# Delta inverse: transposes on VectorE, half-width inner products, and an earlier decay sum

### Which function is being tuned?

```python
m = jnp.where(strict, jnp.einsum("nbhid,nbhjd->nbhij", kb, kc) * decay, 0.0)
eye = jnp.eye(C, dtype=m.dtype)
t_inv = jnp.linalg.solve(eye + m, jnp.broadcast_to(eye, m.shape))
u = t_inv @ (vc * bc[..., None])
w = t_inv @ (kb * jnp.exp(G)[..., None])
```

### What was edited?

Four things are done. The fourth decay sum is issued on TensorE ahead of the key products, not behind them. The first X is transposed by VectorE (32x32 blocks within SBUF; the first X is zero outside its 2x2 diagonal blocks) and the identity is added by VectorE from SBUF; the 64 block products with the identity that did it on TensorE are gone in each direction. The inner products move the 32 columns that the mask keeps, not all 64, and the mask pass reads and writes 256 columns, not 512. VectorE's order changes with it: both key multiplications stand ahead of the first inverse, and those of the second direction, its first inverse and its transpose stand together behind the first mask pass.

```diff
                 log_decay(2)
+                log_decay(3)
...
                 token_products(2, kT, kT, range(NT))
-                log_decay(3)
-
-                def first_transposes(dr):
-
-                    pe.wait_ge(*s.gd_Xv(dr + 1))
-                    for g in (2 * dr, 2 * dr + 1):
-                        block_products(4 + g, X[:, g], None).then_inc(s.gd_xt.up, 1)
...
-                            mm = pe.matmul(bank[2 * dr + c][rows[k], CH * n:CH * (n + 1)], M[rows[c], g, 2 * u + k, :],
-                                           XT[rows[c], g, 2 * u + k, :], start=True, stop=True)
+                            mm = pe.matmul(bank[2 * dr + c][rows[k], CH // 2 * n:CH // 2 * (n + 1)], M[rows[c], g, 2 * u + k, :],
+                                           changing(XTpairs[rows[c], 8 * dr + n, k:k + 1, :], v, 1 - dr)[:, 0],
+                                           start=True, stop=True)
...
-                first_transposes(0)
                 for v in range(LEVELS):
                     level_in(0, v)
                     if v:
                         level_out(1, v - 1)
-                    else:
-                        first_transposes(1)
                     level_out(0, v)
...
                 def with_keys(g):
 
+                    v.wait_ge(*s.gd_kk(1))
                     v.wait_ge(*s.gd_Eb(g + 1))
...
-                def first_transposed(g):
-
-                    v.wait_ge(*s.gd_xt(g + 1))
-                    v.tensor_tensor(XT[:, g], bank[4 + g][:, :].rearrange("p (x n) -> p x n", n=CH), eye,
-                                    ALU.add).then_inc(s.gd_XT.up, 1)
+                def first_transposed(dr):
...
+                    v.wait_ge(*s.gd_Xv(dr + 1))
+                    v.transpose(flat(XT), flat(X)).then_inc(s.gd_xt.up, 1)
+                    v.wait_ge(*s.gd_xt(dr + 1))
+                    for g in (2 * dr, 2 * dr + 1):
+                        v.tensor_tensor(XT[:, g], XT[:, g], eye, ALU.add).then_inc(s.gd_XT.up, 1)
...
                 retention_means()
-                first_inverse(0)
                 for g in range(2):
                     with_keys(g)
-                    first_transposed(g)
-                first_inverse(1)
+                first_inverse(0)
+                first_transposed(0)
                 def masked_inner(dr, q):
 
                     v.wait_ge(*s.lv_mm1(2 * q + dr + 1))
+                    z = 2 ** (q + 1)
+                    kept = gmask(dr, 3 + q).rearrange("p x (s h z) -> p x s h z", h=2, z=z)[:, :, :, 1 - dr, :]
                     for c in range(2):
-                        v.tensor_tensor(T1pairs[:, 8 * dr:8 * dr + 8, c, :],
-                                        bank[2 * dr + c][:, :].rearrange("p (x n) -> p x n", n=CH),
-                                        gmask(dr, 3 + q), ALU.mult).then_inc(s.lv_T1.up, 1)
+                        v.tensor_tensor(T1half[:, 8 * dr:8 * dr + 8, c, :].rearrange("p x (s z) -> p x s z", z=z),
+                                        bank[2 * dr + c][:, 0:BW].rearrange("p (x s z) -> p x s z", x=8, z=z),
+                                        kept, ALU.mult).then_inc(s.lv_T1.up, 1)
...
                     else:
                         for g in (2, 3):
                             with_keys(g)
-                            first_transposed(g)
+                        first_inverse(1)
+                        first_transposed(1)
                     updated(0, q)
```

More of the change, by code:

```diff
@@ L84 @@
            "rt_tp": "gq_tp", "rt_T": "gq_T", "rt_yt": "gq_yt", "rt_y": "gq_y", "rt_rs": "gq_rs",
-           "u_mm": "gd_D", "u_ok": "gd_E", "qt_mm": "gd_M", "qt_ok": "gd_Eb", "gd_A": "gd_xt", "w_ok": "gd_ng", "w_mm": "gd_Xv",
+           "u_mm": "gd_D", "u_ok": "gd_E", "qt_mm": "gd_M", "qt_ok": "gd_Eb", "w_ok": "gd_ng", "w_mm": "gd_Xv",
            "rt_iv": "l2_ok"}
@@ L96 @@
     "cT_mm": 8, "cT_ok": 8, "l2_p": 4, "l2_sq": 1, "l2_rs": 1, "l2_ok": 1, "qk_mm": 4, "qk_ok": 4, "gl_mm": 1, "gl_ok": 1, "gl_e": 1,
-    "gd_ng": 2, "gd_D": 4, "gd_E": 4, "gd_Eb": 4, "gd_Em": 1, "gd_kk": 2, "gd_M": 4, "gd_Xp": 2, "gd_Xv": 2, "gd_xt": 4, "gd_XT": 4,
+    "gd_ng": 2, "gd_D": 4, "gd_E": 4, "gd_Eb": 4, "gd_Em": 1, "gd_kk": 2, "gd_M": 4, "gd_Xp": 2, "gd_Xv": 2, "gd_xt": 2, "gd_XT": 4,
     "gd_A": 4, "gd_R": 1, "gd_q": 2, "gd_k": 1, "qt_mm": 4, "qt_ok": 4,
@@ L465, in build_program @@
         rows = [slice(CH * c, CH * (c + 1)) for c in range(2)]
-        XTpairs, T1pairs = (area(at, 4 * NT, 2, CH) for at in (A_GQ + 2048, A_TR + 2048))
+        XTpairs = area(A_GQ + 2048, 4 * NT, 2, CH)
+        T1half = area(A_TR + 2048, 4 * NT, 2, CH // 2)
         def changing(x, v, second):
@@ L1176, in block_products @@
                         mm = pe.matmul(bank[b][rows[c], CH * x:CH * (x + 1)], left[rows[c], x, :],
-                                       ident[rows[c], rows[c]] if right is None else right[rows[c], x, :], start=True, stop=True)
+                                       right[rows[c], x, :], start=True, stop=True)
                     return mm
@@ L1182, in _, with inner_products @@
                 token_products(2, kT, kT, range(NT))
-                log_decay(3)
-                def first_transposes(dr):
-                    pe.wait_ge(*s.gd_Xv(dr + 1))
-                    for g in (2 * dr, 2 * dr + 1):
-                        block_products(4 + g, X[:, g], None).then_inc(s.gd_xt.up, 1)
-                def inner_products(dr):
+                def inner_products(dr, v):
                     for n in range(8):
@@ L1204, in outer_products @@
                         for c, k in ((0, 0), (1, 1), (0, 1), (1, 0)):
-                            right = T1pairs[rows[k], 8 * dr + n, c:c + 1, :]
                             mm = pe.matmul(bank[2 * dr + k][rows[c], at], X[rows[k], g, 2 * u + c, :],
-                                           changing(right, v, 1 - dr)[:, 0], start=True, stop=True)
+                                           T1half[rows[k], 8 * dr + n, c, :], start=True, stop=True)
                     mm.then_inc(s.lv_mm2.up, 1)
@@ L1235, in level_in @@
                         first_level(dr)
-                    inner_products(dr)
+                    inner_products(dr, v)
                     inverse_transposes(2 * dr, v)
                     inverse_transposes(2 * dr + 1, v)
-                first_transposes(0)
                 for v in range(LEVELS):
@@ L2835, in first_inverse, with flat @@
                     ins.then_inc(s.gd_Xv.up, 1)
-                def first_transposed(g):
-                    v.wait_ge(*s.gd_xt(g + 1))
-                    v.tensor_tensor(XT[:, g], bank[4 + g][:, :].rearrange("p (x n) -> p x n", n=CH), eye,
-                                    ALU.add).then_inc(s.gd_XT.up, 1)
+                def first_transposed(dr):
+                    def flat(x):
+                        return x[:, 2 * dr:2 * dr + 2].rearrange("p g x n -> p (g x n)")
+                    v.wait_ge(*s.gd_Xv(dr + 1))
[3 more added lines that the diff above has]
+                        v.tensor_tensor(XT[:, g], XT[:, g], eye, ALU.add).then_inc(s.gd_XT.up, 1)
                 def with_queries(g):
```

### What does the profiler show before the change?

One profiled execution on the slowest core, in us unless ns is written; L12 is line 12 of the kernel. 1 busy time (PEld: TensorE's weight loads), 2 busy tenths in 40 slices (PEclk: granted clock), 3 DMA queues, 4 the chain that ended last, 5 costly groups with the idle time before them and its releaser, 6 DMA issues. The chain is left out here.

```text
span 2134.5 us, 35847 instructions
## 1 busy us (share of the span) xinstructions
PE 2067.6 (97%) x14758; PEld 1716.1 (80%) x14758; DVE 1566.1 (73%) x2161; ACT 1147.7 (54%) x1541; POOL 143.4 (7%) x118
## 2 busy tenths in 40 slices
PE   8999899999999999998998999999999999999997
PEld 5887787888888888877877899788888888888886
DVE  4546765889567555447566667699999999999998
ACT  4253443333432222234644345588888888888886
POOL 0013520000000000000035100100000000000000
PEclk9999999999999999999999999999999999999999
DMA  6700034454155544413000544599999999999995
GB/s 264 266 26 2 3 122 158 178 217 173 65 222 195 199 189 193 171 62 116 23 1 4 218 179 158 211 395 384 372 383 374 396 377 385 377 378 383 372 421 198
DMA packets 68485, 470.12 MB, mean 220 GB/s; under 512 B 7712, under 2 KB 8672, under 8 KB 14048
## 3 DMA queue, kind: packets, MB, share of 16 engines
q1 hardware_dynamic: 62464, 441.62, 53.5%
q10 hardware_dynamic: 4704, 21.98, 2.6%
q0 software_dynamic: 1152, 4.19, 0.5%
HBM read 455.15 MB, written 12.62 MB: 219 GB/s over the span
## 5 line engine op out<-in xcount | busy, mean ns | idle before, releaser
L2476 DVE TENSOR_TENSOR wsp_l<-ring,wsp_h 128x1024 fp32r<-128x1024 f32 x528 | 643.0, 1224 | 48.3 <-ACT wsp_h L1585 13.0
L1585 ACT CAST wsp_h<-ring 128x1024 fp32r<-128x1024 f32 x528 | 554.8, 1053 | 136.3 <-PE bank L729 80.7
L727 PE MATMUL bank<-wsp_h,xTs_h 128*128 128x512 f32 x704 | 278.6, 396 | 1.4 <-DVE wsp_l L2476 0.7
L729 PE MATMUL bank<-wsp_h,xTs_l 128*128 128x512 f32 x704 | 274.5, 390 | 0.0
L728 PE MATMUL bank<-wsp_l,xTs_h 128*128 128x512 f32 x704 | 274.3, 390 | 0.0
L2106 ACT CAST dsp_h<-ring 128x1024 fp32r<-128x1024 f32 x66 | 69.2, 1048 | 244.3 <-PE bank L1460 172.7
L3084 DVE TENSOR_TENSOR dsp_l<-ring,dsp_h 128x1024 fp32r<-128x1024 f32 x66 | 80.9, 1225 | 145.5 <-ACT dsp_h L2106 145.2
L1353 PE MATMUL bank<-u_hi,gsp_h 128*128 128x512 f32 (+1 forms) x512 | 174.1, 340 | 0.0
L1353 PE MATMUL bank<-u_hi,gsp_l 128*128 128x512 f32 (+1 forms) x512 | 172.1, 336 | 0.0
L1353 PE MATMUL bank<-x_lo,gsp_h 128*128 128x512 f32 (+1 forms) x512 | 172.0, 336 | 0.0
L2382 DVE SCALAR_TENSOR_TENSOR products<-ring,cond_rows 128x1024 bf16<-128x1024 f32 x128 | 156.5, 1223 | 5.0 <-DVE dsp_l L3084 0.5
(11 more groups left out here) (400 smaller groups left out, 4098.4 us busy)
## 6 DMA issues: line engine op xcount, KB each, us to landing
ring<-in_moe_tiles_dram SPq DMA_DIRECT2D x264, 1024.0 KB, 7.1
ring<-in_ada_tiles_dram SPq DMA_DIRECT2D x48, 1024.0 KB, 4.8
ring<-in_ffn_tiles_dram SPq DMA_DIRECT2D x33, 1024.0 KB, 6.9
ring<-in_gate_tiles_dram SPq DMA_DIRECT2D x32, 1024.0 KB, 6.9
ring<-in_in_tiles_dram SPq DMA_DIRECT2D x22, 1024.0 KB, 4.9
arena<-in_branch_tiles_dram ACTq DMA_DIRECT2D x8, 1024.0 KB, 7.5
ring<-in_out_tiles_dram SPq DMA_DIRECT2D x8, 1024.0 KB, 4.8
x_rows<-arena SPq DMA_DIRECT2D x1, 3584.0 KB, 16.4
```

What stands on the lines that cost most here:

```text
L727: pe.matmul(o, xTs[0][:, kk, :], whi[:, k, :], start=(kk == 0), stop=False)
L729: mm = pe.matmul(o, xTs[1][:, kk, :], whi[:, k, :], start=False, stop=(kk == KD - 1))
L1585: act.copy(wsp[0][:, g % 4, :], half_slot(MOE0, g)).then_inc(s.gq_o.up, 1)
L2476: v.tensor_tensor(wsp[1][:, g % 4, :], half_slot(MOE0, g), wsp[0][:, g % 4, :], ALU.subtract).then_inc(s.gq_pt.up, 1)
```

### How long did it take before?

| what | before |
|---|---|
| three runs, us | 2138.61, 2138.18, 2135.0 |
| the profiled execution, us | 2136.34 |
| its span, us | 2134.5 |
| TensorE matmul busy | 2067.6 us (97%) |
| VectorE busy | 1566.1 us (73%) |
| ScalarE busy | 1147.7 us (54%) |

### What was expected?

TensorE, not VectorE, was taken to limit the five levels. In each layer 4.2 us won against 2.5 us lost left 1.7 us, 3.4 us in all (about 0.16%): 2135 us predicted, range 2129 to 2141.

### Faster or slower?

New time over old: 1.0067, so slower.

The kernel with the change took 2153.86 us (median of five runs, 2152.11 to 2156.96) against 2138.18 us for the kernel before, run beside it (median of five as well, 2135.0 to 2142.49). The ratio is 1.0067, with a 95% interval of 1.0056 to 1.0078: slower by some 14 to 16 us, where 3.4 us less had been forecast.

A forecast was written before the change was run, and what follows sets the result against it.

The forecast's parts named there:

- 2.5 us lost ahead of the levels: Ahead of the levels, each layer: first inner product near 247.0 us, not 244.76; second direction about 2.5 us late.
- 4.2 us won in them: In the levels, each layer: 128 weight load and matmul pairs gone, issue gaps nearly vanishing, some mask-pass waits shrinking; 4.2 us.
- the clock: TensorE in the levels: the forecast named no clock change; products were to run at the pace of their weight loads.
- TensorE's gaps of "issue" inside the groups: Inside inner-product groups, 3.5 us idle, read as slow instruction arrival; should nearly vanish with less to deliver and more time.
- The front: VectorE ahead of the levels: keys 1.3, first inverse 1.3, transpose 1.2, two additions 1.3 us; first inner product near 247.0.
- Thirty-two columns hardly shorten the products.: Inner products in the levels: half the columns hardly shortens them, since they run at the pace of their weight loads.
- The shorter mask pass only lengthens VectorE's idle time.: VectorE in the levels: mask pass from 685 to about 418 ns, mostly adding idle time, since TensorE is the limit.
- The moved decay sum holds up the key products.: TensorE ahead of the levels: with the fourth decay sum first, key products end near 241.7 us, not 239.76.
- The way to the other side that was named: Strongest counter-case: gaps tied to each stretch of instructions remain, longer front costs 2.5 us each layer, 2143 us; no chance given.

### Why was the prediction wrong?

The main cause of the measured outcome is two things together. VectorE's chain ahead of the inverse became longer, so that the first inner product of the doubling levels started 3.7 and 3.5 us later in the two layers, with TensorE idle for 6.95 us ahead of it; and behind this idle time, and with the narrower inner products again inside the levels, TensorE's clock fell to half, and the five levels took 9.0 us more in the two layers together. With idle matmuls in TensorE's two gaps, and inner products of 64 columns again, the clock was 1.00 throughout, the levels took 0.8 us more than before, and the kernel took 2144.58 us, not 2153.86: ratio 1.0028 against 1.0067, with intervals that don't meet. So some 6 to 7 us of the loss are the longer front, and some 8 us came back with the full clock. Not all of these need be TensorE's own: in that run the second direction's two additions also took 1.35 us and not 2.67 in each layer, at another place among GpSimd's passes. That the faster products moved them there is likely, but was not tested apart. With the gaps filled and the narrow products kept the kernel took 2148.65 us; the interval of this run touches that of the change, so how much is the gap and how much the width is not settled.

The prediction had put 2.5 us lost ahead of the levels against 4.2 us won in them, in each layer. Two of its steps failed by about 8 us each over the two layers: the clock, which it put at nothing, and the gain, which did not come. A third, the loss ahead of the levels, was 7.2 us and not 5.

Point by point:

- **The clock was not in the forecast at all; this is the first step that failed.** The prediction let TensorE wait until 247 us and then go on at the pace of before. After 6.95 us of idle time the granted clock was 0.50, and 64 inner products took 1.93 us in place of 1.16. The Trainium skill, "TensorE: Matmul & The Clock Gate", Part 1 under "What's actually happening", says that the array's clock is gated by how busy TensorE has lately been; this trace agrees, with the two levels 1.00 and 0.50.
- **TensorE's gaps of "issue" inside the groups, 3.5 us in each layer, would nearly vanish, since TensorE has fewer instructions; this is the second step that failed.** They did not vanish: 3.1 us after, and 3.1 us in the run with the short mask pass alone, which took no instructions away; in the run at full clock they were 2.3 us, with another 1.2 us ahead of the outer products. Most of the gain of 4.2 us in each layer rested on this, beside the 128 products with the identity that left TensorE. Of the gain nothing is seen: even at full clock the levels took 45.32 and 46.17 us, where they had taken 45.27 and 45.38. TensorE waited for VectorE where it had worked on those products (9.6 us ahead of the first layer's inner products, 1.7 before). Nothing shows what ends the gaps; that TensorE waits for instructions was only argued, and the change is no support for it.
- **The front: a first inner product 2.2 us later, from two additions of 1.3 us.** The mechanism was right, the additions were mis-sized: 2.96 us in place of 1.3, and the start was 3.7 us later. Some 1.3 us is what two additions took before, when they read PSUM (0.68 us each). With one operand moved to SBUF, both were there, and GpSimd was reading and writing SBUF too. With the transpose written into PSUM the two additions took 1.29 us and the kernel 2145.62 us. The Trainium skill, "SBUF — State Buffer", section "Who interferes with whom", states that a VectorE instruction with two SBUF inputs contends with a GpSimd instruction that reads SBUF; both engines' rows agree (GpSimd's four passes went from 5.39 to 4.49 us). The transpose, forecast at 1.2 us, took 1.25.
- **"Thirty-two columns hardly shorten the products."** Right: in the kernel before with narrow products and the short mask pass alone, 64 of them took 1.13 us, where 64 wide ones took 1.16. But they brought a lower clock that was not looked for: 0.66 between 260 and 270 us, in a kernel of 2140.71 us; with 64 columns and the same short mask pass the clock was 1.00 and the kernel took 2138.54 us. The intervals of the two times overlap, so the clock is shown and its price is not.
- **The shorter mask pass only lengthens VectorE's idle time.** Right: 418 ns as forecast, idle time from 7.2 to 10.6 us, though not all of that is the pass: with it alone, at full clock, the idle time was 8.1 us, and the ratio 1.0001.
- **The moved decay sum holds up the key products.** Right: they ended at 242.83 us and VectorE waited 1.37 us for them. With the sum put back the first inner product came 2.1 us earlier in each layer, but the second direction's additions took 3.69 us in place of 2.67, and the kernel took 2152.92 us, not told apart from the change.
- **The way to the other side that was named**, gaps that remain and a longer front of 2.5 us in each layer, 2143 us, is close to what the front alone cost (2144.58 us at full clock). It had the gaps right, and lacked the clock.

### What carries over to other kernels?

Before work is moved off TensorE, look at how long TensorE will then be idle, and at what clock the profile shows it to go on: here 4.2 us to be won on paper in each layer came to nothing, and 6.95 us of idle time left the stretch behind it at half clock. Taking half the columns off the inner products gained 0.03 us for 64 of them, and the clock fell in the levels. An operand that moves from PSUM to SBUF can change the price of a VectorE operation when GpSimd works in SBUF beside it (two additions took 2.96 us in place of 1.29), so take the price from a row with the same places, not only the same shape.

### What was not expected of the hardware?

The width of the moving operand alone, 32 columns or 64 in tiles of 64x64, with the same number of instructions and nearly the same time for a group (1.13 and 1.16 us), went with a granted clock of 0.66 or 1.00 in the same stretch. Gaps of 0.8 to 1.8 us inside a group of inner products, in the second level, stand in all the traces, with 32 columns and with 64. With 64 columns the clock stayed full behind them, even behind 1.80 us; with 32 columns it was at half behind some (1.28, 1.56 and 1.82 us) and full behind others (0.85 and 1.55 us).

What VectorE pays when it meets GpSimd in SBUF changed with a small shift in time: the second direction's two additions took 2.67 us with the change, and 1.35 us with TensorE's gaps filled, where GpSimd's pass of 0.25 us beside them took 0.72.
